# Half of a unit's v rows read beside the next unit's u rows

### What does this kernel compute?

```python
def block(xb):                                  # 128 tokens
    q = (xb @ w_q).reshape(128, 8, 2, 128)
    s1 = einsum('thd,hkd->thk', q[:, :, 0], k1)
    s2 = einsum('thd,hkd->thk', q[:, :, 1], k2)
    v1, i1 = top_k(s1, 16)
    v2, i2 = top_k(s2, 16)
    ...
    best_s, best_pos = top_k(cand_s, 16)        # 8 heads x 16 experts per token
    idx = take_along_axis(cand_i, best_pos, axis=-1)
    gate = softmax(best_s, axis=-1)
    ue = u[idx]                                 # 128 rows of 1024 per token
    act = gelu(einsum('td,thkd->thk', xb, ue))
    ve = v[idx]                                 # 128 more rows per token
    return einsum('thk,thkd->td', gate * act, ve)
```

### Which lines change?

In units 1, 2, 6, 7 and 8 only the first 32 of 64 v steps stay behind the gelu; the other 32, and then `fin`, are interleaved with the u steps of the next unit that are still in `rest`. The v stretch that is left holds the search of the next unit; the queries that stood there in units 1 and 6 move into the u stretch of the same unit, and the prompt's second-layer projections from tile 14 on, with its recurrence, move from unit 2's v rows to unit 3's u rows.

```diff
@@ -170,32 +170,38 @@
     entry = {0: (0, 0, norms(1, 0) + projections(1, 0, 0, 20)), 1: (1, 0, []), 6: (3, 0, [])}
     ahead = {1: keys_values(1) + spread_pairs(attention(1, 0), outputs(1)) + [(("keys", 1), 0)] + queries(1, 0)}
     prompt_q = queries(2, 0)
-    beside_u = {0: projections(1, 0, 20), 1: attention(1, 1),
+    beside_u = {0: projections(1, 0, 20), 1: attention(1, 1) + queries(1, 1),
                 2: spread_pairs(attention(1, 2) + attention(1, 3), modulations(1, N_ADA // 2, N_ADA)) + queries(1, 2),
-                3: keys_values(2) + spread_pairs(attention(2, 0), outputs(2)) + [(("keys", 1), 0)] + queries(1, 3),
+                3: projections(2, 0, 14) + scans(2, 0, 1) + keys_values(2)
+                + spread_pairs(attention(2, 0), outputs(2)) + [(("keys", 1), 0)] + queries(1, 3),
                 4: norms(3, 0) + projections(3, 0),
                 5: norms(3, 1) + projections(3, 1) + scans(3, 3, 4) + keys_values(3)[:6],
-                6: attention(3, 1), 7: attention(3, 2) + queries(3, 2), 8: attention(3, 3) + queries(3, 3)}
+                6: attention(3, 1) + queries(3, 1), 7: attention(3, 2) + queries(3, 2), 8: attention(3, 3) + queries(3, 3)}
     beside_v = {0: scans(1, 0, 4),
-                1: queries(1, 1) + spread_pairs(choice(1, 1), modulations(1, 0, N_ADA // 2)),
-                2: spread_pairs(choice(1, 2), norms(2, 0) + projections(2, 0, 0, 20)) + projections(2, 0, 20)
-                + scans(2, 0, 1),
+                1: spread_pairs(choice(1, 1), modulations(1, 0, N_ADA // 2)),
+                2: spread_pairs(choice(1, 2), norms(2, 0) + projections(2, 0, 0, 14)),
                 3: [(("keys", 2), 0)] + spread_pairs(choice(1, 3), prompt_q[:-1]) + prompt_q[-1:] + choice(2, 0),
                 4: scans(3, 0, 3),
                 5: keys_values(3)[6:] + spread_pairs(attention(3, 0), outputs(3)) + [(("keys", 3), 0)] + queries(3, 0),
-                6: queries(3, 1) + choice(3, 1), 7: choice(3, 2), 8: choice(3, 3),
+                6: choice(3, 1), 7: choice(3, 2), 8: choice(3, 3),
                 9: [(("y", u), 3) for u in range(NU - 5, NU - 1)]}
     dense = {0: 0.85, 5: 0.85}
+    kept = {1: NCV // 2, 2: NCV // 2, 6: NCV // 2, 7: NCV // 2, 8: NCV // 2}
     for u in range(NU):
         out += alone(ahead.get(u, []))
         rest = [(("u", u, c), 1) for c in range(NCU)]
         if u in entry:
             steps, rest = chosen_and_read(*entry[u])
             out += steps
+        if u - 1 in kept:
+            last = [(("v", u - 1, c), 1) for c in range(kept[u - 1], NCV)] + [(("fin", u - 1), 0)]
+            rest = spread_pairs(rest, last)
         out += spread(rest, beside_u.get(u, []), dense.get(u, 1.0))
         out.append(("gelu", u))
-        out += spread([(("v", u, c), 1) for c in range(NCV)], beside_v[u], dense.get(u, 1.0))
-        out.append(("fin", u))
+        n = kept.get(u, NCV)
+        out += spread([(("v", u, c), 1) for c in range(n)], beside_v[u], dense.get(u, 1.0))
+        if u not in kept:
+            out.append(("fin", u))
     return out + [("y", NU - 1)]
 
 
```

### What did one profiled run look like?

One profiled execution on the slowest core, in us unless ns is written; L12 is line 12 of the kernel. 1 busy time (PEld: TensorE's weight loads), 2 busy tenths in 40 slices (PEclk: granted clock), 3 DMA queues, 4 the chain that ended last, 5 costly groups with the idle time before them and its releaser, 6 DMA issues. The chain is left out here.

```text
span 4978.7 us, 51332 instructions
## 1 busy us (share of the span) xinstructions
PE 3128.4 (63%) x18926; PEld 1942.7 (39%) x18926; DVE 2885.5 (58%) x7102; ACT 596.3 (12%) x1287; POOL 2875.9 (58%) x2565
## 2 busy tenths in 40 slices
PE   6759587721787768457696853781187657657036
PEld 5555544520544544254264352350153431541001
DVE  1338773269346663776777569207825873783750
ACT  2211021200101111110011110310010100100000
POOL 0027573057556545774677756446656767777776
PEclk9679798665796679778898975995589679679569
DMA  6469794178899879998999987797889899999999
GB/s 216 144 201 325 257 350 189 63 250 276 294 415 364 329 297 386 364 419 352 375 380 389 397 334 271 272 360 255 271 316 416 312 403 419 339 416 418 349 389 371
DMA packets 447639, 1611.54 MB, mean 324 GB/s; under 512 B 55328, under 2 KB 57760, under 8 KB 445600
## 3 DMA queue, kind: packets, MB, share of 16 engines
q0 software_dynamic: 368640, 1342.34, 71.1%
q1 hardware_dynamic: 78752, 265.93, 14.4%
HBM read 1604.63 MB, written 3.44 MB: 323 GB/s over the span
## 5 line engine op out<-in xcount | busy, mean ns | idle before, releaser
L627 POOL DMA_INDIRECT ring<-in_peer_u,eidx x1280 | 1631.2, 1274 | 1284.9 <-DVE eidx L1457 595.9
L627 POOL DMA_INDIRECT ring<-in_peer_v,eidxT x1280 | 1244.5, 972 | 795.3 <-PE acc L914 461.3
L1481 DVE CUSTOM_DVE_ANT_0 ring<-ring,h 128x1024 f32<-128x1024 f32 x1280 | 1519.9, 1224 | 241.0 <-DMA ring<-in_peer_u,eidx 230.7
L914 PE MATMUL acc<-ring,wz 128*32 128x512 f32 x5120 | 1123.7, 626 | 236.4 <-DMA ring<-in_peer_v,eidxT 225.6
L914 PEld LDWEIGHTS acc<-ring,wz 128*32 128x32 f32 x5120 | 262.5, 112 | 917.1 <-issue 861.3
L867 PE MATMUL pp<-hT,wring 128*128 128x128 f32 x2560 | 349.8, 300 | 86.4 <-DMA wring<-in_w_q 86.0
L867 PEld LDWEIGHTS pp<-hT,wring 128*128 128x128 f32 x2560 | 332.3, 213 | 126.8 <-DMA wring<-in_w_q 97.9
L669 PE MATMUL tb<-ident,lat 128*128 128x128 f32 (+1 forms) x412 | 103.2, 400 | 437.4 <-DVE lat L1463 426.9
L711 PE MATMUL pp<-wring,hT 128*128 128x128 f32 (+1 forms) x2240 | 279.4, 289 | 35.8 <-DMA wring<-in_w_in 19.7
L711 PEld LDWEIGHTS pp<-wring,hT 128*128 128x128 f32 x2240 | 273.7, 205 | 51.7 <-DMA wring<-in_w_in 22.3
L839 PE MATMUL tb<-U,lat 128*128 128x64 f32 x672 | 152.7, 404 | 179.6 <-ACT lat L954 179.6
(11 more groups left out here) (196 smaller groups left out, 3314.1 us busy)
## 6 DMA issues: line engine op xcount, KB each, us to landing
wring<-in_w_q SPq DMA_DIRECT2D x160, 512.0 KB
wring<-in_w_in SPq DMA_DIRECT2D x125, 512.0 KB
wring<-in_w_ada SPq DMA_DIRECT2D x96, 512.0 KB
wring<-in_w_out SPq DMA_DIRECT2D x80, 512.0 KB
ring<-in_peer_u,eidx POOLq DMA_INDIRECT x1280, 6.4
ring<-in_peer_v,eidxT POOLq DMA_INDIRECT x1280, 7.1
wkvb<-in_keys SPq DMA_DIRECT2D x5, 1024.0 KB, 6.6
wqb<-in_wqb SPq DMA_DIRECT2D x4, 1152.0 KB, 10.9
```

What stands on the lines that cost most here:

```text
L627: pool.indirect_dma_start(ring[:, n % GR, :], None, A[table], bass.IndirectOffsetOnAxis(ap=rows, axis=0),).then_inc(s_g[n % GR], 16)
L914: ins = nc.tensor.matmul(acc[32 * q:32 * q + 32, half * 512:(half + 1) * 512], wz[:, at:at + 32], row[:, half * 512:(half + 1) * 512], sta ...
L1481: v.tensor_tensor_reduce(rows, rows, h2[:, u % 2, :], 1.0, 0.0, ALU.mult, ALU.add, dot[:, n:n + 1])\
```

### What were the times without the change?

| what | value |
|---|---|
| median of three runs | 4968.6 us (4961.18 to 4975.71) |
| the profiled execution: its own time, its span | 4981.38 us, 4978.7 us |
| busy share of the span: TensorE, VectorE, GpSimd, ScalarE | 63%, 58%, 58%, 12% |
| bytes read from memory, mean rate | 1604.63 MB, 323 GB/s |
| granted TensorE clock, mean | 0.784 |
| chain that ended last, largest parts | POOL ring 11%, DMA of v rows 5%, DMA of u rows 2% |
| idle GpSimd, ended by: search result, v matmuls, u dot products | 595.9 us, 473.5 us, 365.4 us |

### What happened to the run time?

Run time went up by 1.9%.

The changed kernel takes 5053.16 us, median of ten runs (5032.76 to 5068.93), against 4960.69 us for the kernel before, also ten runs: ratio 1.0187, 95% interval 1.0167 to 1.0207. It is about 92 us slower. The profiled execution has a span of 5056.2 us (before: 4978.7 us); the bytes and each engine's number of instructions are the same, so only the order has changed.

A forecast was written before the change was run, and what follows sets the result against it. The prediction took the gathers to bound the kernel where the change acts; -75 us (mixing) + 60 us (moved queries) - 25 us (shifted prompt pass) = -40 us, giving 4928 us, range 4855 to 5010 us.

The forecast's parts named there:

- That term of the sum: Moving the queries of units 1 and 6 into their u stretches loses about 30 us each, 60 us together.
- 65 us lost less 30 us of weights: One unit's queries with norm and scores take 65 us; beside v rows they cost mainly 12.6 MB, about 30 us.
- the gain of 75 us from mixing v rows into the u stretch: In five units, u rows at the v rate save 0.17 us each, 109 us; 75 us of it counted on.
- the way to the other side: v rows wait in TensorE's order behind attention and queries, hold ring buffers and stall u rows; slower: 0.27.
- The 5030 us that it named for that case: End time if stalled mixed stretches lose 44 us each in three or four units: about 5030 us.
- its own loss of 44 us in three or four units: A mixed stretch of 113 MB at 357 instead of 415 GB/s loses 44 us, in three or four units.
- The 25 us from the prompt's shifted pass: Moving the prompt's second pass from unit 2's v rows to behind unit 3's u rows brings 25 us back.
- the 46 us that the slow stretch would gain at 415 GB/s: Unit 2's v rows, held at 352 GB/s for 300 us by the prompt's pass, would be 46 us shorter.
- mixing thins out the dot products beside the gathers: Mixing 64 v rows into the u stretch thins out VectorE's dot products; descriptors took 1274 ns (u), 972 ns (v).

### Why was the prediction wrong?

It forecast 4928 us, a gain of 40 us, and the kernel became 92 us slower.

- **The main cause of the outcome: the queries of units 1 and 6 moved to where few rows are left to read.** With those two moves alone, and no v row mixed, the kernel took 5044.8 us against 4962.3 us, ratio 1.0171, of the 1.0187 of the whole change. At the end of these u stretches 32 u rows are left, because the others were read beside the unit's own search. Once they are issued, ten v rows fill the ring, and GpSimd stands still for 41 us until the queries are through, which stand in the plan ahead of the gelu that the v rows need; over the last 89 us the transfers run at 248 GB/s. The moves delay the two gelus by 78 and 93 us, and give back 48 and 47 us in the v stretches, of which unit 6's still needs 165 us for 128 rows. With the queries put back into v stretches of half the length, and all else of the change kept, the kernel took 5066.1 us (ratio 1.0224): there, too, the rows run out before queries and search are done.
- **That term of the sum was only somewhat small.** The prediction priced the two moves at 60 us; its own parts, 65 us lost less 30 us of weights, give 35 us each and 70 us together. The trace of the moves alone shows 30 + 46 = 76 us, the timed runs 82 us. The mechanism was foreseen in the main: TensorE had been nearly idle there (24 of 220 us), and the queries' time no longer lay under gathers. That GpSimd would run out of buffers behind a late gelu was not named.
- **The step that failed is the gain of 75 us from mixing v rows into the u stretch.** The price was 0.17 us for each of 128 u rows in five units, cut by a third for TensorE's order, which leaves 15 us a unit. Mixing in units 7 and 8 alone, which needs no move, left the time where it was (ratio 1.0005, 0.9976 to 1.0034). Between units 8 and 9 it does what was forecast: 252 us for what cost 183 + 83 = 266 us apart, at 410 GB/s. That is the one stretch with no attention and no queries beside it. With them the mixed stretch of unit 8 takes 308 us instead of 207 + 83 = 290 us, at 378 GB/s, so the other way round. Attention and queries do not always turn it round: unit 1's rows mixed into unit 2's u stretch, which has them too, took 455.7 us from gelu to gelu where the moves alone took 473.3 us, while unit 6's rows mixed into unit 7's took 390.2 us instead of 377.7 us. What sets unit 2's stretch apart was not tested.
- **Why mixing loses in unit 8's stretch** is seen in GpSimd's time, for 197 gathers in both stretches of the changed kernel (waits of GpSimd: total us, times, longest; first unit 8's stretch, then unit 9's):

```profile
POOL ring L633 <- issue: 55.5, 182, 0.3
POOL ring L633 <- PE acc L920: 17.6, 11, 4.5
POOL ring L633 <- DVE dot L1487: 8.3, 4, 4.9
...
POOL ring L633 <- issue: 59.2, 194, 0.3
POOL ring L633 <- PE acc L920: 1.3, 3, 0.7
```

  In unit 9's stretch GpSimd is hardly held up: 191 us of descriptors (its work to issue the gathers) and 59 us between them make up its 252 us. In unit 8's, it waits 26 us for buffers that TensorE and VectorE hold, and its descriptors take 222 us, 31 us more for the same number. The descriptors' 31 us and 25 us more of waiting, less 4 us of shorter gaps, make 52 of the 56 us between 252 and 308 us. Of these 56 us, 24 were there without mixing (207 against 183 us). The waiting for TensorE, 17.6 us, is what the prediction named as the way to the other side: v rows that wait behind attention and queries and hold the ring. The 5030 us that it named for that case came near the measured time, but by luck: for the greater part the time was lost by another cause, and its own loss of 44 us in three or four units, added to the forecast, gives 5060 or 5104 us. Why a descriptor takes longer in that stretch was not tested. In the trace 37 of its descriptors take 1.5 us or more, against 4 in unit 9's stretch, and VectorE does 52 of the 128 dot products there in unbroken runs of four or more, against 8.
- **The 25 us from the prompt's shifted pass did not come either; this step failed too.** With that part alone, and half of unit 2's v rows kept, the ratio was 1.0019 (0.9994 to 1.0045), no change up to 22 us more. The prediction took about half of the 46 us that the slow stretch would gain at 415 GB/s, and named no loss for the u rows beside which the pass was laid. The kernel before read the last 124 us of unit 3's u rows at 419 GB/s; in the changed kernel the stretch that took the projections and the recurrence runs at 359 GB/s with 64 v rows in it, little above the 352 GB/s over 300 us that unit 2's v rows had before. From unit 2's gelu to unit 3's it takes 455.7 us instead of 423.8 us.
- **What held** is that mixing thins out the dot products beside the gathers: in unit 9's stretch a gather's descriptors fall from 1164 to 972 ns in the mean (143.2 us for 123 gathers, 191.4 us for 197). In unit 8's they fall only from 1252 to 1128 ns.

The Trainium skill, in "PSUM — Partial Sum Buffer", section "Engine vs sequencer instructions", says that the queues of ScalarE, VectorE and GpSimd are strict FIFO. The trace agrees for ScalarE: at the end of unit 6's u stretch the last dot product is done at 3723 us, but the gelu starts at 3766 us, behind ScalarE's copies of the queries' results, for which it waits 26.4 and 15.7 us.

The Trainium skill, in "Perfetto Trace Analysis", section "Roofline", gives about 435 GB/s as what the 16 DMA engines allow one core that works alone. The best stretch read here, unit 7's v rows in the kernel before, moved 419 GB/s, which agrees with such a bound.

How far the parts add up: in the traces the stretches that the change touches differ by 64 us (units 1 and 6, moves and mixing together), 32 us (the pass with unit 2's rows) and -2 us (units 7 and 8), together 94 us, against 92 us in the timed runs. The forecast's terms for these three, with 15 us of mixing a unit, are 60 - 30 = 30 us, -25 - 15 = -40 us and -30 us. The pass with unit 2's rows is the least sure of them: 19 to 36 us by the spread of the traces, at most 22 us by the timed runs of that part alone.

### What carries over to other kernels?

Work that frees no buffer, put ahead of the step that the next stage waits for, was hidden here only while there were rows left to read; count the rows that are still to be issued there and the depth of the ring before moving it. A chain such as queries and search (189 us) needs a read of that length beside it; halving the stretch that hid it exposed the rest in both places where it was put. Price a mixture of two streams from a stretch that has the same other work beside it: mixed rows moved at 410 GB/s where only their own matmuls ran on TensorE, and at 378 GB/s beside attention and queries. And ask what the place that takes moved work loses: 124 us at 419 GB/s were given up for the pass.

### What was not expected of the hardware?

A v row's descriptors can take as long as a u row's while VectorE's dot products run, so it is the neighbour and not the table that sets their time. Over the trace of the changed kernel, descriptors that lie wholly beside dot products take about 1.40 us for u rows and 1.33 us for v rows in the mean; where VectorE is idle both take 0.94 us. At the end of unit 6's u stretch in the changed kernel the v row issued at 3714.66 us took 1.99 us, and those at 3727.71 and 3728.95 us took 0.93 and 0.94 us. In between VectorE had finished its last dot product (not every descriptor beside one is slow: the one at 3719.24 us took 0.93 us), and it then waited 43.7 us for the gelu (waits of VectorE from 3600 to 4160 us: total, times, longest):

```profile
DVE gl L1494 <- ACT gl L1142: 43.7, 1, 43.7
```

So v rows that are moved beside dot products lose part of what the u rows win, as the means of 1274 to 1200 ns for u rows and 972 to 1016 ns for v rows show.
